# Who issues the up matrices: a second DMA queue for a third of the expert weights

## The chip, the cores and the metric

The kernel runs on one core of one Trainium2 chip. The metric is the device time of one execution, in microseconds (us). The kernel before was timed three times: 1861.2, 1862.55 and 1864.75 us, median 1862.55 us.

## The reference: what is computed

256 tokens of width 1024 pass three layers, all in float32. Layer 1 mixes forgetting attention and a state space model; layer 2 mixes a gated causal convolution and attention to a memory; layer 3 mixes causal attention and attention to the memory. Each layer ends with a mixture of 32 experts, of which each token uses two out of one group:

```
for e in range(N_EXPERTS):
    h = silu(xt @ w_gate[e]) * (xt @ w_up[e])
    y = y + combine[:, e:e + 1] * (h @ w_down[e])
```

An expert of layer 1 has three matrices of 1024 x 256 (1 MB each), an expert of layers 2 and 3 has three of 1024 x 512 (2 MB each). The kernel streams all of them from HBM, whichever tokens were routed where: 101 MB in layer 1 and 201 MB in each of the layers 2 and 3.

## The kernel before, in words

**Steps.** The three mixtures of experts are called e1, e2 and e3. e1 works in 8 steps of 4 experts, e2 and e3 in 16 steps of 2 experts. In every case a step reads 12 MiB of weights: the gate matrices, the up matrices and the down matrices of its experts, 4 MiB of each kind.

**Buffers.** The weights lie in `ring`, 6 slots of 2 MiB. In e1 each slot holds two matrices. Every kind has one place only (`moe_slots`): the up matrices of step n+1 go where the up matrices of step n lie, so a matrix can be loaded once TensorE has used the one before it in its place, and not earlier. `used[hs]` counts the uses of a place, `loaded[hs]` its loads.

**TensorE in a step** (`moe` in the tensor block, lines 765 to 846): the products with the gate matrices into PSUM bank 5 and with the up matrices into bank 6 (both are line 799; `g` is 0 for gate and 1 for up), the gather of the next step's tokens (line 753) with the transposes of h between (lines 808 and 813), the products with the down matrices (line 831), and the scatter to the tokens (line 843). It waits for each kind of matrix just before it uses it (`arrived`), and its last product with a matrix increments `used`.

**SyncE** issues every load of expert weights, in the order of use: `load_group` waits for each `used[hs]` and then issues the load (line 515), gate, up, down, one step after the other. After the last step of a mixture it goes on to the 2 MiB chunks of the next layer's weights (`load_chunk`, line 407), in the same order-keeping way: a chunk waits for the last use of its slot. The first step's matrices are loaded before the mixture starts (`FIRST_LOADS`). All of that is on SyncE's DMA queue, q1 in the profile.

**ScalarE in a step** (lines 1226 to 1234): SiLU of bank 5 when the gate products are done; then a copy of half of the gathered tokens (line 1206); then the copy of the transposed h (line 1232), for which the down products wait; then a copy of half of the down products (line 1234). ScalarE also issues some small loads on a DMA queue of its own (q10): the rows of the norms (lines 1302 and 1320), the memory (line 1306), the router's weights (line 1217).

**VectorE in a step** (`step_`): the one-hot matrices of the next step, SiLU times up (line 1655), the other halves of the copies (lines 1643, 1662) and the copy of the transposed shares (line 1659).

A step that overflows an expert's places has a loop of its own at the end of each mixture; SyncE issues the loads there, before and after.

Of the kernel before, what the change touches and what calls it, by code (L numbers as in the profile page):

```python
# [23 lines left out]
ACT = mybir.ActivationFunctionType  # L24
# [7 lines left out]
T = 256  # L32
# [6 lines left out]
GROUP = {"e1": 4, "e2": 2, "e3": 2}  # L39
CAPS = {e: P // x for e, x in GROUP.items()}  # L40
STEPS = {e: NE // x for e, x in GROUP.items()}
# [42 lines left out]
FIRST_LOADS = {"e1": (0, 1, 2, 3, 4, 5, 6, 7, 8, 9, 10, 11), "e2": (3, 4, 5, 0, 2, 1), "e3": (1, 2, 3, 4, 0, 5)}  # L84
# [8 lines left out]
def _build(ctx, nc, ins, out):  # L93
# [5 lines left out]
    def flag(name):  # L99

        if name not in sems:
            sems[name] = ctx.enter_context(nc.semaphore(name))
        return sems[name]
# [80 lines left out]
    sg = at(5376, 512)  # L184
    hT = at(5888, 4, P)
    og = at(6400, D)
# [58 lines left out]
    psum = ctx.enter_context(nc.psum_tensor("psum", [P, 8, 512], F32))  # L245
# [107 lines left out]
    def full(eng, *name):  # L353

        b, m = plan[name]
        eng.wait_ge(bank_full[b], m + 1)
        return psum[:, b, :]
# [4 lines left out]
    def evacuated(eng, *name):  # L362
# [9 lines left out]
    last_use = {"u": ("u", 1), "q": ("q", 1), "k": ("k", 1), "v": ("v", 1), "glu": ("glu", 1), "pa": ("pa", 3),  # L372
# [7 lines left out]
    loaded = [flag(f"loaded{s}") for s in range(2 * NSLOT)]  # L380
    used = [flag(f"used{s}") for s in range(2 * NSLOT)]
    loads, moe_uses = [0] * (2 * NSLOT), [0] * (2 * NSLOT)
    holder = [None] * NSLOT
    where, moe_loads, moe_used, moe_after = {}, {}, {}, {}
    for part, (names, width) in enumerate(zip(STREAM, (3, NSLOT, NSLOT))):
# [5 lines left out]
        e = f"e{part + 1}"  # L391
        moe_loads[e], moe_used[e], moe_after[e] = list(loads), list(moe_uses), list(holder)
        holder = [None] * NSLOT
        for s in range(2 * NSLOT):
            n = 8 if part == 0 else 16 * (s % 2 == 0)
# [20 lines left out]
    def moe_slots(e, u):  # L416

        if e == "e1":
            return [(hs, 2, u) for hs in (6, 7, 8, 9, 10, 11, 0, 1, 4, 5, 2, 3)]
        return [(2 * w, 2, u) for w in range(6)]  # L420

    def moe_view(e, hs):
        return ring[:, hs // 2, (hs % 2) * 2048:(hs % 2) * 2048 + (2 if e == "e1" else 4) * 1024]
# [36 lines left out]
    SEED = 1  # L460

    def moe_wait(eng, e, name, value):

        eng.wait_ge(flag("moe_" + name), value + (before_layer(e, name) + SEED))
# [9 lines left out]
    OVF_PE = 5  # L474
    OVF_VEC = {e: 2 * x + 7 for e, x in GROUP.items()}

    block = ctx.enter_context(nc.Block())
    small_sem = flag("constants_loaded")
    NSMALL = 3
# [2 lines left out]
    @block.sync  # L482
    def _(sp):

        sp.dma_start(x_sb[:, :, :], ins["x"].rearrange("(h p) d -> p h d", p=P)).then_inc(flag("x_loaded"), 16)
        sp.dma_start(vec[:, :], ins["vec"]).then_inc(small_sem, 16)
        sp.dma_start(wf[:, :, :], ins["wf"]).then_inc(small_sem, 16)
        sp.dma_start(brow[:, :], ins["brow"].partition_broadcast(P)).then_inc(small_sem, 16)
        load_chunk(sp, STREAM[0][0])
        for jj in range(4):  # L490
            r = slice(32 * jj, 32 * jj + 32)
            for c_ in range(2):
                own = ins["b_blk"][c_].rearrange("p (q j) s -> p q j s", q=NQ)[r, :, jj, :]
                sp.dma_start(b_rows[r, c_, :, :], own).then_inc(flag("b_loaded"), 16)
        sp.dma_start(wr[:, :, :], ins["wr"][0]).then_inc(flag("router_w"), 16)
        for c in STREAM[0][1:]:
            load_chunk(sp, c)
        for part, e in enumerate(("e1", "e2", "e3")):
            if part == 0:
                full(sp, "y", NQ - 1)  # L500
            base = moe_used[e]

            X = GROUP[e]
            last = STEPS[e] // 2 - 1

            def load_group(u, step, i):

                for w, (hs, per, at_u) in enumerate(moe_slots(e, u)):
                    sp.wait_ge(used[hs], i * per + (base[hs] + at_u + SEED))
                    load_expert(w, hs, step)  # L510

            def load_expert(w, hs, step):

                expert = step * X + w % X
                sp.dma_start(moe_view(e, hs), ins[e + ("_gate", "_up", "_down")[w // X]][expert, :, :]).then_inc(loaded[hs], 16)


            for w in FIRST_LOADS[e]:
                hs = moe_slots(e, 0)[w][0]
                if moe_after[e][hs // 2]:  # L520
                    full(sp, *last_use[moe_after[e][hs // 2]])
                load_expert(w, hs, 0)
            with sp.Fori(0, last) as i:
                load_group(1, i * 2 + 1, i)
                load_group(0, i * 2 + 2, i + 1)
            load_group(1, STEPS[e] - 1, last)


            after(sp, "vec", e + "_items")
            n = sp.value_load(ovf[0:1, 2 * NOVF:2 * NOVF + 1], min_val=0, max_val=ITEMS[e] // X)  # L530
            with sp.If(n > 0):
                with sp.Fori(0, n) as k:
                    for w, (hs, per, _) in enumerate(moe_slots(e, 0)):
                        expert = sp.value_load(ovf[0:1, bass.ds(k * X + (NOVF + w % X), 1)], min_val=0, max_val=NE - 1)
                        sp.wait_ge(used[hs], moe_used[e][hs] + STEPS[e] // 2 * per + SEED)
                        sp.wait_ge(flag(e + "_ovf_pe"), k * OVF_PE + (2, 2, 4)[w // X])
                        sp.dma_start(moe_view(e, hs), ins[e + ("_gate", "_up", "_down")[w // X]][expert, :, :]).then_inc(
                            flag(e + f"_ovf_loaded{w // X}"), 16)
                sp.wait_ge(flag("moe_sum_ready"), int(e[1]))
            if part < 2:  # L540
                for c in STREAM[part + 1]:
                    load_chunk(sp, c)
        for th, name in enumerate(("x_final0", "x_final")):
            after(sp, "vec", name)
            sp.dma_start(out[th * P:(th + 1) * P, :], x_sb[:, th, :]).then_inc(flag("stored"), 16)
        sp.wait_ge(flag("stored"), 32)
# [614 lines left out]
    def _(ac):  # L1161
# [38 lines left out]
        def moe(e):  # L1200
            F = 2 if e == "e1" else 4
            FW = F * P
            X = GROUP[e]

            def gathered(par):
                act(xg[:, par, 0:4, :], psum[:, 4, :].rearrange("p (k c) -> p k c", k=4), ACT.Copy).then_inc(flag("moe_xgA"), 1)  # L1206

            take_T(e + "xT")

            after(ac, "vec", e + "_gd")  # L1210
            step(act(r_ge, r_gd, ACT.Exp))
            finish(ac, "act", e + "_ge")
            after(ac, "vec", e + "_d21")
            step(act(r_p2, r_d21, ACT.Exp))
            finish(ac, "act", e + "_p2")
            if e != "e3":
                ac.dma_start(wr[:, :, :], ins["wr"][int(e[1])]).then_inc(flag("router_w"), 16)

            moe_wait(ac, e, "gathA", 1)
            gathered(0)  # L1220
            with ac.Fori(0, STEPS[e] // 2) as i:
                for u in range(2):
                    def c(k, per=1):
                        return i * (2 * per) + (u * per + k)

                    hs, per, at_u = moe_slots(e, u)[X - 1]
                    ac.wait_ge(used[hs], i * per + (moe_used[e][hs] + at_u + 1 + SEED))
                    act(sg[:, 0:FW], psum[:, 5, 0:FW], ACT.Silu).then_inc(flag("moe_silu"), 1)  # L1228
                    moe_wait(ac, e, "gathA", c(2))
                    gathered(1 - u)  # L1230
                    moe_wait(ac, e, "T", c(1))
                    act(hT[:, 0:F, :], psum[:, 5, 0:FW].rearrange("p (f c) -> p f c", f=F), ACT.Copy).then_inc(flag("moe_hT"), 1)
                    moe_wait(ac, e, "down", c(1))
                    act(og[:, 0:512], psum[:, 4, :], ACT.Copy).then_inc(flag("moe_outA"), 1)  # L1234
            after(ac, "vec", e + "_items")
            n = ac.value_load(ovf[0:1, 2 * NOVF:2 * NOVF + 1], min_val=0, max_val=ITEMS[e] // X)
            with ac.If(n > 0):
                with ac.Fori(0, n) as k_:
                    ac.wait_ge(flag(e + "_ovf_pe"), k_ * OVF_PE + (OVF_PE + 2))
                    act(sg[:, 0:FW], psum[:, 5, 0:FW], ACT.Silu).then_inc(flag(e + "_ovf_silu"), 1)  # L1240
# [856 lines left out]
```

## Time and profile before

| | |
|---|---|
| profiled execution, its own time | 1863.3 us |
| its span, first to last instruction | 1861.5 us |
| median of the runs | 1862.55 us |
| granted TensorE clock, mean | 0.945 |
| TensorE matmul busy | 1681.8 us, 90% |
| DMA queue of SyncE (q1) | 563.22 MB, 72.7% of 16 engines' span |
| DMA queue of ScalarE (q10) | 6.06 MB, 0.9% |

The profile is of one execution. An engine's busy time is the sum of its instructions' times; the share of busy time is a mean over stages which have different limits, so each stage has to be read by itself. The chain of waits is followed back from the last instruction; a row there has its start, its length and what ran or was waited for. In the timeline, PE is TensorE, SPq and ACTq are the sequencers of SyncE and ScalarE, and in brackets stands how long the engine had been idle and what ended it.

### The profile page before, as it was taken

What the parts mean: (1) busy time and instruction counts of PE and PEld (TensorE: products, weight loads), DVE (VectorE), ACT (ScalarE), POOL (GpSimd) and SP (SyncE); (2) the same over time, 40 slices, a digit from 0 to 9 for tenths busy, and PEclk for the clock granted to TensorE, in tenths of its full rate; (3) what the DMA queues carried; (4) which work ended last, traced back from release to release, by engine and by line L of the source; (5) the groups of instructions that cost most, each with busy time, mean ns of one, the idle gap of its engine ahead of it and who ended that gap; (6) DMA issues with size and microseconds to landing.
All of it is one profiled execution on the core that took longest, in us unless ns stands there. A gap on an engine that the chain in (4) does not pass through costs nothing.

```text
span 1861.5 us, 28764 instructions
## 1 busy us (share of the span) xinstructions
PE 1681.8 (90%) x11768; PEld 892.8 (48%) x11769; DVE 536.0 (29%) x1261; ACT 254.2 (14%) x533; POOL 41.7 (2%) x68
## 2 busy tenths in 40 slices
PE   6778999776869988999999999799889999999996
PEld 4457757443448754344344343485454434434342
DVE  4796323200116733211111111332332111111112
ACT  2002202100011410010011000022211001101010
POOL 6100000000000000000000000000000000000000
PEclk9789999888889988999999999899979999999998
DMA  6222354999994124999999999723139999999993
GB/s 228 90 91 91 125 226 155 422 422 422 421 426 173 68 113 174 424 429 428 428 428 429 428 428 428 307 107 120 56 147 426 427 428 429 428 428 428 428 429 162
DMA packets 49559, 570.03 MB, mean 306 GB/s; under 512 B 5728, under 2 KB 7136, under 8 KB 9184
## 3 DMA queue, kind: packets, MB, share of 16 engines
q1 hardware_dynamic: 47648, 563.22, 72.7%
q10 hardware_dynamic: 1856, 6.06, 0.9%
q8 instruction: 36, 0.59, 0.1%
q14 instruction: 19, 0.16, 0.0%
HBM read 568.21 MB, written 1.05 MB: 306 GB/s over the span
## 4 chain that ended last, share of the span: by engine, by line
PE 67%; DMA 17%; DVE 9%; issue 3%; POOL 2%; PEld 1%; ACT 1%; SPq 1%; PEldq 0%; DVEq 0%; ACTq 0%; POOLq 0%
PE psum L799 23%; DMA ring<-in_e_up 17%; PE psum L831 9%; PE psum L641 8%; PE psum L753 6%; PE psum L843 5%; PE psum L649 3%; PE psum L1128 2%; PE psum L703 2%; PE psum L1084 1%; PE psum L1046 1%; PE psum L683 1%; PE psum L729 1%; DVE arena L1818 1%; PE psum L670 1%
## 5 line engine op out<-in xcount | busy, mean ns | idle before, releaser
L799 PE MATMUL psum<-ring,arena 128*32 128x512 f32 (+2 forms) x5120 | 525.7, 569 | 58.7 <-DMA ring<-in_e_up 39.9
L799 PEld LDWEIGHTS psum<-ring,arena 128*32 128x32 f32 x5120 | 174.4, 115 | 406.2 <-issue 397.1
L831 PE MATMUL psum<-ring,arena 128*32 128x512 f32 (+1 forms) x2304 | 255.5, 594 | 1.9 <-DMA ring<-in_e_down 1.9
L1655 DVE TENSOR_TENSOR arena<-arena,psum 128x512 f32<-128x512 f32 (+1 forms) x40 | 25.4, 634 | 596.4 <-PE psum L799 596.4
L641 PE MATMUL psum<-xT,ring 128*128 128x256 f32 x640 | 148.7, 395 | 4.4 <-ACT xT L1173 2.0
L753 PE MATMUL psum<-arena,x_sb 128*128 128x128 f32 x1088 | 140.3, 284 | 9.2 <-DVE arena L1625 9.2
L753 PEld LDWEIGHTS psum<-arena,x_sb 128*128 128x128 f32 x1088 | 131.1, 198 | 36.2 <-issue 36.2
L843 PE MATMUL psum<-arena 128*128 128x512 f32 x320 | 148.0, 605 | 0.0
L831 PEld LDWEIGHTS psum<-ring,arena 128*32 128x32 f32 x2304 | 70.9, 110 | 157.2 <-issue 157.2
L641 PEld LDWEIGHTS psum<-xT,ring 128*128 128x128 f32 x640 | 126.8, 200 | 25.7 <-issue 7.4
L843 PEld LDWEIGHTS psum<-arena 128*128 128x128 f32 x320 | 57.5, 189 | 90.9 <-issue 90.9
L1662 DVE COPY arena<-psum 128x512 f32<-128x512 f32 x40 | 27.7, 692 | 225.4 <-PE psum L831 225.4
L1228 ACT ACTIVATE arena<-psum 128x512 f32<-128x512 f32 (+1 forms) x40 | 22.2, 554 | 484.8 <-PE psum L799 484.8
L1206 ACT ACTIVATE arena<-psum 128x512 f32<-128x512 f32 x43 | 25.7, 597 | 386.2 <-PE psum L753 386.2
L1643 DVE COPY arena<-psum 128x512 f32<-128x512 f32 x43 | 29.7, 692 | 152.9 <-PE psum L753 152.9
L649 PE MATMUL psum<-ring,xT 128*128 128x512 f32 (+1 forms) x160 | 64.5, 563 | 0.0
L1234 ACT ACTIVATE arena<-psum 128x512 f32<-128x512 f32 x40 | 23.9, 597 | 186.7 <-PE psum L831 186.7
L1946 DVE SCALAR_TENSOR_TENSOR arena<-arena,vec 128x256 f32<-128x256 f32 x120 | 48.4, 478 | 0.0
L649 PEld LDWEIGHTS psum<-ring,xT 128*128 128x128 f32 x160 | 31.0, 195 | 31.5 <-issue 30.3
L641 PE MATMUL psum<-arena,ring 128*128 128x256 f32 x192 | 43.5, 390 | 2.5 <-ACT arena L1289 2.5
L629 PE MATMUL psum<-ident,x_sb 128*128 128x128 f32 x64 | 15.5, 427 | 29.4 <-DVEq L444 29.4
L641 PEld LDWEIGHTS psum<-arena,ring 128*128 128x128 f32 x192 | 37.5, 196 | 8.6 <-issue 3.2
(309 smaller groups left out, 1351.0 us busy)
## 6 DMA issues: line engine op xcount, KB each, us to landing
ring<-in_e_up SPq DMA_DIRECT2D x64, 2048.0 KB, 17.2
ring<-in_e_down SPq DMA_DIRECT2D x64, 2048.0 KB, 15.6
ring<-in_e_gate SPq DMA_DIRECT2D x64, 2048.0 KB, 14.4
ring<-in_stream SPq DMA_DIRECT2D x27, 2048.0 KB, 12.1
ring<-in_e_gate SPq DMA_DIRECT2D x32, 1024.0 KB, 18.8
ring<-in_e_up SPq DMA_DIRECT2D x32, 1024.0 KB, 19.0
ring<-in_e_down SPq DMA_DIRECT2D x32, 1024.0 KB, 20.5
rows<-in_rows ACTq DMA_DIRECT2D x9, 512.0 KB, 6.5
```

The source lines that it names most:

```text
L641: last = mm(psum[:, b, n * T:(n + 1) * T], w[:, k, c * P:(c + 1) * P], rhs[:, k, :], start=(k == 0), stop=(k == K - 1))
L649: last = mm(psum[:, b, 0:c1 - c0], lhs[:, k0 + k, th * P:(th + 1) * P], w[:, k, c0:c1], start=(start and k == 0), stop=(stop and k == K - 1))
L703: last = mm(psum[:, b, n * T:(n + 1) * T], w[:, k, c * P:(c + 1) * P], rhs[:, k, :], start=(k == 0), stop=(k == KD - 1))
L753: last = mm(psum[:, (4, 7)[half], k * P:(k + 1) * P], tok[:, th, (4 * half + k) * P:(4 * half + k + 1) * P], S[:, par, th, :], start=(th = ...
L799: last = mm(psum[r, 5 + g, 0:FW], xg[:, u, k, r], w, start=(k == 0), stop=(k == KD - 1))
L831: last = mm(psum[r, (4, 7)[half], :], hT[:, f, r], w, start=(f == 0), stop=(f == F - 1))
L843: last = mm(psum[:, 2 * th + half, :], SwT[:, th * P:(th + 1) * P], og[:, half * 512:(half + 1) * 512], start=False, stop=False, skip_grou ...
L1128: return mm(psum[:, b, :], yT[:, k, th * P:(th + 1) * P], w3o[k // 4][:, k % 4, hf * 512:(hf + 1) * 512], start=not started, stop=(k == MT ...
L1206: act(xg[:, par, 0:4, :], psum[:, 4, :].rearrange("p (k c) -> p k c", k=4), ACT.Copy).then_inc(flag("moe_xgA"), 1)
L1643: ve.tensor_copy(xg[:, par, 4:8, :], psum[:, 7, :].rearrange("p (k c) -> p k c", k=4)).then_inc(flag("moe_xgB"), 1)
L1662: ve.tensor_copy(og[:, 512:1024], psum[:, 7, :]).then_inc(flag("moe_outB"), 1)
L1946: stt(out=conv[:, n, :], in0=hpad[:, n, bass.ds(i * TAP_STEP + (d + 1), T)], scalar=dw[:, bass.ds(i * TAP_STEP + (d + 1 + n * TAPS), 1)], ...
```

## The change

The code that issues a mixture's loads becomes a function, `load_experts`, which SyncE calls. Its `load_group` leaves out the up matrices. Those are issued by ScalarE, in its own step, after SiLU and before the copy of the gathered tokens, and so on ScalarE's DMA queue. The up matrices of the first step stay with SyncE, and so does all that comes after a mixture. ScalarE's loop is one round (two steps) shorter, and the last two steps stand behind it, since there are no loads to issue in the last step. The order in which TensorE uses the matrices, the places, the sizes and the sources of all loads are as before.

```
+    def load_experts(eng, e):
+        X, base, last = GROUP[e], moe_used[e], STEPS[e] // 2 - 1
+        def load_expert(w, hs, step):
+            expert = step * X + w % X
+            eng.dma_start(moe_view(e, hs), ins[e + ("_gate", "_up", "_down")[w // X]][expert, :, :]).then_inc(loaded[hs], 16)
+        def load_group(u, step, i):
+            for w, (hs, per, at_u) in enumerate(moe_slots(e, u)):
+                if w // X != 1:
+                    eng.wait_ge(used[hs], i * per + (base[hs] + at_u + SEED))
+                    load_expert(w, hs, step)
...
@@ sync engine @@
-                for w, (hs, per, at_u) in enumerate(moe_slots(e, u)):
-                    sp.wait_ge(used[hs], i * per + (base[hs] + at_u + SEED))
-                    load_expert(w, hs, step)
...
+            load_experts(sp, e)
@@ scalar engine @@
-            with ac.Fori(0, STEPS[e] // 2) as i:
+            def step_(u, n, i, loads):
+                hs, per, at_u = moe_slots(e, u)[X - 1]
+                ac.wait_ge(used[hs], i * per + (moe_used[e][hs] + at_u + 1 + SEED))
+                act(sg[:, 0:FW], psum[:, 5, 0:FW], ACT.Silu).then_inc(flag("moe_silu"), 1)
+                if loads:
+                    for x in range(X):
+                        hs, per, at_u = moe_slots(e, u)[X + x]
+                        ac.wait_ge(used[hs], i * per + (moe_used[e][hs] + at_u + 1 + SEED))
+                        ac.dma_start(moe_view(e, hs), ins[e + "_up"][(n + 1) * X + x, :, :]).then_inc(loaded[hs], 16)
+                moe_wait(ac, e, "gathA", n + 2)
+                gathered(1 - u)
+                moe_wait(ac, e, "T", n + 1)
+                act(hT[:, 0:F, :], psum[:, 5, 0:FW].rearrange("p (f c) -> p f c", f=F), ACT.Copy).then_inc(flag("moe_hT"), 1)
+                moe_wait(ac, e, "down", n + 1)
+                act(og[:, 0:512], psum[:, 4, :], ACT.Copy).then_inc(flag("moe_outA"), 1)
+            with ac.Fori(0, STEPS[e] // 2 - 1) as i:
                 for u in range(2):
...
+                    step_(u, i * 2 + u, i, True)
+            for u in range(2):
+                step_(u, STEPS[e] - 2 + u, STEPS[e] // 2 - 1, u == 0)
```

## Rows read from the trace of the kernel before

**Rows 1.** The page: 40 slices of the span, DMA share (tenths) and GB/s.
```profile
DMA  6222354999994124999999999723139999999993
GB/s 228 90 91 91 125 226 155 422 422 422 421 426 173 68 113 174 424 429 428 428 428 429 428 428 428 307 107 120 56 147 426 427 428 429 428 428 428 428 429 162
```

**Rows 2.** Windows: length, busy us (instructions) by engine, granted clock, DMA share, GB/s.
```profile
400.00:450.00 50.00, 34.80 (x338) 20.12 (x339) 4.82 (x10) 4.68 (x9) 0.00 (x0) 0.86 1.01 422
726.00:780.00 54.00, 54.00 (x447) 22.33 (x440) 13.62 (x37) 5.25 (x8) 0.00 (x0) 1.00 0.99 420
840.00:900.00 60.00, 60.00 (x503) 24.11 (x496) 8.90 (x16) 6.44 (x10) 0.00 (x0) 1.00 1.01 428
```

**Rows 3.** Chain of waits: start us, us, what; one step of e2, then the waits.
```profile
919.80 13.87 PE psum L799 x128
933.67 1.98 PE psum L753 x16
938.09 7.00 PE psum L831 x64
945.10 3.63 PE psum L843 x8
948.73 13.87 PE psum L799 x128
...
1050.12 21.69 DMA ring<-in_e_up
1071.93 7.10 PE psum L799 x63
...
1138.16 21.75 DMA ring<-in_e_up
1160.03 7.07 PE psum L799 x64
...
1800.42 21.75 DMA ring<-in_e_up
```

**Rows 4.** Timeline of e1's steps 6 and 7 (start us, us, engine, line).
```profile
490.69 1.77 SPq L515 DMA_DIRECT2D ring<-in_e_gate  x4
495.31 5.90 PE L799 MATMUL psum<-ring,arena 128*32 128x256 f32 x64 [4.60 <-DMA ring<-in_e_up]
501.22 1.76 SPq L515 DMA_DIRECT2D ring<-in_e_up  x4
503.23 0.60 ACT L1206 ACTIVATE arena<-psum 128x512 f32<-128x512 f32 x1 [12.02 <-PE psum L753]
503.72 0.38 ACT L1232 ACTIVATE arena<-psum 128x256 f32<-128x256 f32 x1
505.35 3.64 PE L831 MATMUL psum<-ring,arena 128*32 128x512 f32 x32
508.92 3.70 PE L843 MATMUL psum<-arena 128*128 128x512 f32 x8
515.19 3.66 PE L799 MATMUL psum<-ring,arena 128*32 128x256 f32 x64 [2.58 <-DMA ring<-in_e_gate]
525.13 6.34 PE L799 MATMUL psum<-ring,arena 128*32 128x256 f32 x64 [6.28 <-DMA ring<-in_e_up]
539.18 3.70 PE L843 MATMUL psum<-arena 128*128 128x512 f32 x8
```

**Rows 5.** Timeline of e2's first step: SyncE's issues, and ScalarE's copies.
```profile
724.51 0.88 SPq L515 DMA_DIRECT2D ring<-in_e_gate  x2
731.21 0.81 SPq L515 DMA_DIRECT2D ring<-in_e_up  x2
733.18 0.60 ACT L1206 ACTIVATE arena<-psum 128x512 f32<-128x512 f32 x1 [8.20 <-PE psum L753]
742.64 0.81 SPq L515 DMA_DIRECT2D ring<-in_e_down  x2
```

**Rows 6.** DMA share, 40 slices of 0.75 us, from 715 to 745 us.
```profile
DMA  0000000000000294999999999899999999999999
```

**Rows 7.** Queues from 225 to 228 us: packets, MB, share of 16 engines.
```profile
DMA packets 127, 1.31 MB, mean 436 GB/s; under 512 B 0, under 2 KB 0, under 8 KB 63
...
q1 hardware_dynamic: 64, 1.05, 81.5%
q10 hardware_dynamic: 63, 0.26, 20.9%
```

**Rows 8.** ScalarE's issue of a load: ns min/median/max.
```profile
L1320 ACTq DMA_DIRECT2D rows<-in_rows x8: 335/400/456, 628.6 to 1352.8; - x8
```

**Rows 9.** Who waited for whom: us in total, times, longest us.
```profile
PE psum L799 <- DMA ring<-in_e_up: 39.9, 14, 6.3
...
PE psum L799 <- DMA ring<-in_e_gate: 14.9, 6, 2.6
```

More of the change, by code:

```diff
@@ L475, in _build @@
     OVF_VEC = {e: 2 * x + 7 for e, x in GROUP.items()}
+    def load_experts(eng, e):
[8 more added lines that the diff above has]
+                    load_expert(w, hs, step)
+        for w in FIRST_LOADS[e]:
+            hs = moe_slots(e, 0)[w][0]
+            if moe_after[e][hs // 2]:
+                full(eng, *last_use[moe_after[e][hs // 2]])
+            load_expert(w, hs, 0)
+        with eng.Fori(0, last) as i:
+            load_group(1, i * 2 + 1, i)
+            load_group(0, i * 2 + 2, i + 1)
+        load_group(1, STEPS[e] - 1, last)
     block = ctx.enter_context(nc.Block())
@@ L500, in _ @@
                 full(sp, "y", NQ - 1)
-            base = moe_used[e]
             X = GROUP[e]
-            last = STEPS[e] // 2 - 1
-            def load_group(u, step, i):
-                for w, (hs, per, at_u) in enumerate(moe_slots(e, u)):
-                    sp.wait_ge(used[hs], i * per + (base[hs] + at_u + SEED))
-                    load_expert(w, hs, step)
[L512 to L526, printed above, removed]
+            load_experts(sp, e)
             after(sp, "vec", e + "_items")
@@ L1220, in moe @@
             gathered(0)
-            with ac.Fori(0, STEPS[e] // 2) as i:
-                for u in range(2):
[L1223 to L1234, printed above, removed]
+            def step_(u, n, i, loads):
[14 more added lines that the diff above has]
+            with ac.Fori(0, STEPS[e] // 2 - 1) as i:
+                for u in range(2):
+                    step_(u, i * 2 + u, i, True)
+            for u in range(2):
+                step_(u, STEPS[e] - 2 + u, STEPS[e] // 2 - 1, u == 0)
             after(ac, "vec", e + "_items")
```

## The prediction, made before the changed kernel was run

> **What bounds the kernel now.** I read the page's slices first. Three stretches have the DMA engines at 9 tenths or more and a rate that stands still: 422 GB/s in e1, 428 to 429 in e2 and e3 [rows 1]. Outside them the DMA engines are at a third and the change touches nothing. So everything is decided inside e1, e2 and e3. The windows then say what kind of bound each is [rows 2]: in e1 TensorE is busy 34.8 of 50 us while the DMA engines are full, so e1 waits for weights. In e2 both are full: TensorE 60 of 60 us and DMA 1.01. The chain of waits has to separate these two. A step of e2 takes TensorE 948.73 - 919.80 = 28.93 us and waits for nothing [rows 3]. Its weights are 12.58 MB, at 428.5 GB/s 29.36 us. TensorE is faster by 0.43 us a step, so it starts with a lead (the first step's weights are resident) and eats it. From 1050 us on the chain runs through `DMA ring<-in_e_up`, and the steps then come every 29.36 us (1071.93, ..., 1160.03, three steps on). e3 does the same with its last steps (last such row at 1800.42). In e1 the steps wait about 2.6 us for gate and 4.6 us or more for up [rows 4].
>
> **What the change leaves alone.** The bytes, the places and the moment at which each place becomes free are the same, and the DMA engines have work queued at all times in the three stretches. So the last byte of a mixture arrives when it did before, unless the rate changes. What changes is which bytes come first. Before, one queue delivered in order of issue, which is the order in which TensorE needs them. After, up is on a queue beside gate and down.
>
> **How two queues share.** One place in the trace has both queues full: a weight chunk on q1 (16 KB rows) and the memory on q10 (4 KB rows). Within 3 us q1 moved 64 packets and q10 63 [rows 7]: one for one. The time of one packet is 0.815 x 48 / 64 = 0.61 us on q1 and 0.209 x 48 / 63 = 0.16 us on q10, together 0.77 us for 20 KB on each of 16 engines, which is 427 GB/s: about the rate of q1 alone. So I take: packets alternate, and the sum does not rise. Gate, up and down have rows of equal size, so in the new kernel each queue gets half while both have work. The Trainium skill, page "DMA: Bandwidth & Descriptors", says in "Queues, rings and completion order" that an engine goes round the queues packet by packet. By that rule the halves are the same and so is the sum.
>
> **Times needed.** Issue to first byte: gate was issued at 724.51, the engines start in the slice that ends at 725.5 us, and the slice from 726.25 is half empty [rows 5, 6]; I take 1.5 us, the hole included. Last byte to first product: up of step 12 is the 70th 2.097 MB matrix after the start at 726. 54 us at 420 GB/s and the rest at 428.4 give 1069.7 us; TensorE starts at 1071.9 [rows 2, 3]. That is 2.1 us. Four matrices of e1 (4.19 MB at 422) take 9.93 us, two of e2 9.79 us; call it D.
>
> **e2 and e3.** Let a step's gate products start at 0 and let the step's down matrices arrive at a. Without waits gate is used up at 7.0, up at 13.9, down at 25.4, the next gate starts at 28.9 and the next up must be usable at 35.9, so its last byte must be in at 33.8. Before: after down come gate and up in turn, up is in at a + 2D = a + 19.6, so TensorE waits for nothing as long as a is at most 14.25. After: the next gate has the engines alone from a until up's first byte at 15.4, then half each; gate is in at 2D - 15.4 + 2a. Up then runs alone until down's first byte at 26.9, and shares again; working that through, up is in at 4D - 26.9 + 2a = 12.3 + 2a. It must be in at 33.8, so a may be 10.8 at most. At that a gate is in at 25.8, before its 26.8. So up is again what is waited for, but TensorE has to stand 14.25 - 10.8 = 3.5 us later against the stream of bytes to find its matrices ready. The lead is used up sooner: a starts near 8.5 and grows by 0.43 a step plus about 1 us lost at the start (420 against 428 GB/s over 54 us), so the limit is met at step 3 to 5 and not at 11 or 12. From there both kernels step at 29.36 us. The mixture ends 3.5 us later, once in e2 and once in e3: 7.0 us. Taken in isolation a step can be worth between 0 (engines serve in order of issue) and 9.8 us (up or gate a whole transfer late) for a mixture; I take the value by halves, as the packet row is direct.
>
> **e1.** TensorE needs 5.35 us for gate, 5.85 for up, 4.2 to the start of down, 3.6 for down and 3.7 for the scatter: 22.7 us [rows 4], and a step comes every 29.8. The same bookkeeping: up's first byte at 12.7, gate in at 2D - 12.7 + 2a = 7.2 + 2a, usable 2.1 us later, and this must be 29.8 in a steady step: a = 10.3. Up is then in at 32.6 and usable at 34.7, before 35.2. So the picture of the waits turns over: the wait for up (4.6 us) goes to near nothing, and the wait for gate grows from 2.6 to about 7 us. The end: the last down matrices came at 525.13 - 2.1 + 9.9 = 533.0. Then the last gate starts 10.3 earlier, at 522.7, and the scatter ends 22.7 later, at 545.4. Before it ended at 539.18 + 3.7 = 542.9. That is 2.5 us, with 0 to 7.1 (the whole of the new gate wait) as the ends.
>
> **ScalarE's new work.** An issue takes 0.34 to 0.46 us there [rows 8], on SyncE 0.40 to 0.44 [rows 5]. In e2 two of them end 0.9 us after up is used up, and the next copy (line 1206) may start only 2.0 us after it: hidden, 1.1 us to spare. In e1 four end at 502.98 on SyncE and the copy of line 1206 starts at 503.23; behind it stands the copy of line 1232, done at 504.10, and the down products start at 505.35. So a delay up to 1.2 us is covered, and in e1 TensorE waits for weights anyway. SiLU is issued ahead of the waits and keeps its time. The peeled steps and the longer loop add sequencer work in stretches where ScalarE is idle 12 us in a step. SyncE is freed of work that nobody waited for. I cost all of it at 0; without cover, two slow issues would cost up to 0.5 us in each of 30 steps, 15 us, but nothing shows such issues.
>
> **Sum.** 2.5 + 3.5 + 3.5 = 9.5 us. The later ends go straight on, as each mixture's sum is waited for by VectorE and then TensorE. 1863.3 + 9.5 = 1872.8 for a run like the profiled one; it lay 0.75 us over the median, so 1872.0.
>
> **Rivals.**
> (1) No change, 1862.6 us: the engines finish what was issued first. It needs packets in order of issue; the one-for-one row speaks against it. The Trainium skill, page "DMA: Bandwidth & Descriptors", section "Issuing engines are not separate DMA queues", says that issuing from several engines saves only the sequencer's issue time. Taken as the whole story it gives this rival's time; it says nothing of order, from which my 9.5 us come. Chance 0.12.
> (2) Not slower, by rate: two queues keep the engines fuller. The 3 us with both show 436 GB/s [rows 7], though with packets cut off at the window's edges (one packet of 16 KB more or less on each of 16 engines is 20% of them). Both queues have work from 12.7 to 32.6 us in a step of e1, two thirds, and about half of a step in e2. At 436 in those parts e1 gains 3.2% of 209 us times 0.67, 4.5 us, against 2.5; a step of e2 needs 29.1 us, its drift falls to 0.2 and its waits come to about 1.4 us where they were 2.0. Sum -2.0 - 0.6 - 0.6 = -3.2, so 1859.4. It decides in favour from about 433 GB/s; for over 0.2% faster it needs 437. Chance 0.10.
> (3) Much slower: the change of queue costs rate. Each per cent costs 2.1 us in e1 and 4.7 us each in e2 and e3, which have no lead left to absorb it: 11.5 us on top of the sum, 1883.5. The sum of the packet times (427 GB/s) speaks against it. Chance 0.06.
> (4) The likeliest, halves at the same rate: 0.72, its own range 1867 to 1878.
>
> **Chances and range.** A change of 0.2% (3.7 us) is about what a measurement of this kernel tells from none. Slower by more: nearly all of (4) and (3), 0.77. Same: (1), half of (2): 0.16. Faster: what is left of (2), 0.07. The range reaches down to (1) and up past half of (3): 1862 to 1880.
>
> **What will show it.** In e1 the row of line 799 waiting on in_e_gate should grow from 14.9 us in all to over 40, and that on in_e_up shrink from 39.9 to a few us, those of e2 and e3 [rows 9]. In e2 and e3 the first wait should come between steps 3 and 7, not at 12. The rate stays 422 and 428 in the slices; q10 carries about 155 MB more (28 x 1.05 + 60 x 2.10). Landing times of up get longer or stay (20 us at half rate), those of gate grow by about 7 us in e1. A mixture's end less the start of its first gate: e1 +2.5, e2 +3.5, e3 +3.5. I am wrong if first waits do not move, or if the GB/s row does, or if ScalarE's line 1206 starts later against TensorE's gather and the down products with it.

## The result, and the profile after

The changed kernel takes 1870.88 us (median of 8 runs, 1869.2 to 1876.5), the kernel before 1863.43 us beside it (8 runs, 1861.2 to 1864.75). The ratio is 1.0047 with a 95% interval of 1.0034 to 1.0059: slower by 0.5%, where 1872.0 us was predicted against 1862.55. The profiled execution took 1876.1 us with a span of 1874.2, so it is one of the longer ones (six of the eight lie between 1869.2 and 1871.6 us), and its span is 12.7 us over that of before. What follows about stages rests on it and on a second trace of the same kernel, again of a long execution.

The slices of the page come first (DMA share in tenths, GB/s), with the queues under them. They answer to [rows 1].
```profile
DMA  6222354999993123999999999623139999999993
GB/s 227 90 90 90 124 224 172 422 422 422 422 425 140 68 112 161 423 429 429 428 428 428 429 428 428 290 97 128 50 149 426 428 428 428 429 428 428 429 428 136
...
q1 hardware_dynamic: 34976, 408.03, 52.6%
q10 hardware_dynamic: 14528, 161.26, 20.5%
```
The reader is to see two things. The rate is what it was, 422 GB/s in e1 and 428 in e2 and e3, and the moved bytes are the ones meant: q10 has 161.26 MB where it had 6.06. So the engines work as hard as before and end later.

The waits for matrices, which answer to [rows 9] (total us, times, longest):
```profile
PE psum L800 <- DMA ring<-in_e_up: 57.9, 26, 8.5
...
PE psum L800 <- DMA ring<-in_e_gate: 10.3, 5, 4.0
```
The wait for up is 18 us longer and that for gate 5 us shorter. The chain of waits (start us, us, what) says where the new waits begin; it answers to [rows 3]:
```profile
839.42 13.90 PE psum L800 x127
854.01 21.73 DMA ring<-in_e_up
875.87 7.07 PE psum L800 x64
...
1030.51 21.45 DMA ring<-in_e_up
1052.09 7.10 PE psum L800 x63
1059.88 21.45 DMA ring<-in_e_up
1081.46 7.07 PE psum L800 x64
```
e2 starts at 723.63 here, so the first wait, at 875.87, is in the sixth step (before: in the 13th). The prediction counts steps from 0; in its count these are steps 5 and 12. The steps afterwards come every 29.4 us as before (1081.46 - 1052.09).

From the first gate product to the end of the last scatter of each mixture, in us, from the timelines:

| | e1 | e2 | e3 |
|---|---|---|---|
| before | 224.4 | 464.9 | 464.5 |
| after | 230.4 | 468.1 | 467.9 |
| after, second trace | 229.3 | 468.2 | 468.1 |
| predicted | +2.5 | +3.5 | +3.5 |
| measured, the two traces | +6.0, +4.9 | +3.2, +3.3 | +3.4, +3.6 |

The sum over the first trace is 6.0 + 3.2 + 3.4 = 12.6 of its 12.7 us. The stages between the mixtures keep their lengths (e1's end to e2's start 174.5 us, before 174.3).

### The profile page after: what moved, and what is told of

Same layout as the page of the kernel before. It is cut to its first block, busy times and chain, and to the rows that moved or that the text cites. A ratio compares the mean times of both kernels' runs of the same rounds, so it can differ in the third digit from the quotient of the medians.

```text
span 1874.2 us, 28826 instructions
## 1 busy us (share of the span) xinstructions
PE 1681.7 (90%) x11768; PEld 891.4 (48%) x11769; DVE 536.1 (29%) x1261; ACT 250.5 (13%) x530; POOL 41.6 (2%) x68
## 3 DMA queue, kind: packets, MB, share of 16 engines
q10 hardware_dynamic: 14528, 161.26, 20.5%
## 4 chain that ended last, share of the span: by engine, by line
PE 52%; DMA 31%; DVE 9%; issue 3%; POOL 2%; ACTq 1%; PEld 1%; ACT 1%; PEldq 0%; DVEq 0%; POOLq 0%
DMA ring<-in_e_up 30%; PE psum L800 19%; PE psum L642 8%; PE psum L832 4%; PE psum L754 3%; PE psum L650 3%; PE psum L844 2%; PE psum L1129 2%; PE psum L704 1%; PE psum L1085 1%; PE psum L1047 1%; PE psum L684 1%; ACTq L1231 1%; PE psum L730 1%; DVE arena L1827 1%
## 5 line engine op out<-in xcount | busy, mean ns | idle before, releaser
L800 PE MATMUL psum<-ring,arena 128*32 128x512 f32 (+2 forms) x5120 | 527.2, 568 | 72.0 <-DMA ring<-in_e_up 57.9
L800 PEld LDWEIGHTS psum<-ring,arena 128*32 128x32 f32 x5120 | 173.5, 115 | 421.9 <-issue 412.4
L1652 DVE COPY arena<-psum 128x512 f32<-128x512 f32 x43 | 29.8, 692 | 153.0 <-PE psum L754 153.0
L630 PE MATMUL psum<-ident,x_sb 128*128 128x128 f32 x64 | 15.5, 427 | 29.1 <-DVEq L444 29.1
```

Of the source, the lines that this page charges most:

```text
L800: last = mm(psum[r, 5 + g, 0:FW], xg[:, u, k, r], w, start=(k == 0), stop=(k == KD - 1))
L1652: ve.tensor_copy(xg[:, par, 4:8, :], psum[:, 7, :].rearrange("p (k c) -> p k c", k=4)).then_inc(flag("moe_xgB"), 1)
```

## The experiments

**ScalarE issues the up matrices in e1 alone.**
```
-                if w // X != 1:
+                if w // X != 1 or e != "e1":
...
-                if loads:
+                if loads and e == "e1":
```


> The changed kernel, but ScalarE issues the up matrices in e1 only; in e2 and e3 SyncE issues all. Theory A (two queues share the engines packet for packet, so matrices come in another order than TensorE needs them): e1 ends 5 to 6 us later than before (its first gate to its last scatter 229 to 231 us, before 224.4), because up's first byte comes 3.3 us after its places are free when the other queue is full, and up is then waited for 7 to 8 us a step; e2 and e3 take 464.9 us each as before. Time 1868 to 1870. Rival B (what costs is ScalarE's own issuing work and its peeled loop): e1 has 7 of the 37 steps with issues, so about 1.5 us: 1865. Rival C (rate): a fall of the rate in e1 below 422 GB/s.

Measured 1864.33 us (12 runs, 1861.6 to 1871.5; before 1862.66), ratio 1.0017, 1.0005 to 1.0029. The expected 1868 to 1870 was missed, and the time by itself fits rival B (1865). The 12 executions fall into two groups, seven at 1861.6 to 1864.5 us and five at 1868.2 to 1871.5, so the median stands for the lower group alone. The trace, of an execution of 1863.65 us, speaks against rival B: e1 takes 228.8 us (+4.4, not +1.5), with 47.5 us of waits for up (before 38.3), and e2 and e3 464.6 each, as before. But e2 starts at 717.84 us, before 717.22: the delay is gone by then. The windows (length, busy us by engine, clock, DMA, GB/s) of the 20 us after e1's end show how, first of this kernel:
```profile
548.00:558.00 10.00, 3.67 (x16) 3.27 (x16) 4.39 (x8) 0.86 (x2) 0.00 (x0) 0.67 1.01 424
558.00:568.00 10.00, 9.30 (x43) 8.25 (x44) 2.23 (x3) 9.98 (x33) 0.00 (x0) 0.99 0.64 241
```
and then of the kernel before:
```profile
542.90:552.90 10.00, 3.36 (x16) 3.27 (x16) 3.94 (x6) 0.60 (x1) 0.00 (x0) 0.74 1.02 428
552.90:562.90 10.00, 9.01 (x34) 7.42 (x33) 1.29 (x3) 9.64 (x32) 0.00 (x0) 0.75 0.94 400
```
In the second window TensorE had 0.99 of its clock here and 0.75 before, and did 43 matmuls and not 34. e1 is the stage in which TensorE waits, and its clock goes between its two levels (1.2 and 2.4 GHz) there: 0.86 on average from 400 to 450 us [rows 2]. From e1's end to e2's start this execution took 169.9 us and the one of before 174.3, so it won back 4.4 us there. A later end of e1 is not needed for it. In the single-row kernel below, whose e1 takes 223.7 us, the same window reads
```profile
553.20:563.20 10.00, 9.18 (x43) 8.12 (x44) 2.50 (x5) 9.98 (x33) 0.00 (x0) 1.00 1.02 431
```
and the stretch takes 172.0 us. Of the 13 traces of this document four have a clock of 0.98 or more in that window and a stretch of 169.9 to 172.0 us; the other nine have 0.74 to 0.79 and 173.5 to 174.5 us. What decides the level is not shown. That it also makes the two groups of times is likely, and shown by no trace of the upper group.

**ScalarE issues the up matrices in e2 and e3 alone** (the two conditions turned round).

> The changed kernel, but ScalarE issues the up matrices in e2 and e3 only. Theory A: e1 takes 224.4 us as before, e2 and e3 468.1 each (3.2 us more), the first wait for up comes in step 4 of e2 and not in step 12. Time 1869.5 to 1870.5. Rival B: about 6 us more, spread evenly over the steps, with the step of TensorE longer than 28.93 us before the first wait for a matrix.

Measured 1869.88 us (before 1862.66), ratio 1.0032, 1.0019 to 1.0045. e1 224.3 us, as before; e2 469.2, e3 469.4 (+4.3, +4.9), one us over what was expected, with waits from the fifth step of e2 on (step 4 when counted from 0, as expected). In medians this part of the change costs 7.2 us and the part in e1 1.7, together 8.9 where the whole has 7.5; an interval of such a ratio is some 5 us wide. In the traces of the changed kernel e1 has a larger share, 6.0 of 12.6 us.

**Small loads from ScalarE, all matrices from SyncE.**
```
+                    ac.wait_ge(flag("extra"), n * (16 * X) + 16 * extra_before[e])
...
-                        ac.dma_start(moe_view(e, hs), ins[e + "_up"][(n + 1) * X + x, :, :]).then_inc(loaded[hs], 16)
+                        ac.dma_start(extra[:, x, :], ins[e + "_up"][(n + 1) * X + x, :, 0:64]).then_inc(flag("extra"), 16)
```


> SyncE issues all matrices on its queue as before. ScalarE waits for the same uses and issues as many loads in the same place of its step, but of 256 bytes a partition each, into a tile that nobody reads. Theory A: no change, 1863.4 (the order of the matrices is as before; the small loads are 3 MB in all, under 0.1 us a step on the engines). Rival B: the whole of the loss, 1871. If ScalarE's issuing takes time from TensorE, the down products start later than 4.2 us (e1) or 4.4 us (e2) after the up products end.

Measured 1870.31 us, ratio 1.0038, 1.0025 to 1.0051. My expectation of no change was wrong, and taken alone this run speaks for rival B. But B's sign is absent: in the timeline of e1 the down products start 4.20 us after the first gather matmul (508.47 - 504.27), and before it was 4.2 us too (505.35 - 501.14). In e2 it is 4.43 us, before 4.42. ScalarE's copy of line 1210 comes when TensorE's gather is done. What is longer is the step that waits for weights: 29.6 us in e2 (before 29.36), and in e1 30.25 from one start of the up products to the next (before 29.82). So two small loads of 128 rows cost the full engines 0.2 us and four 0.4: 0.11 us each.
```profile
504.27 2.05 PE L757 MATMUL psum<-arena 128*128 128x128 f32 x16
504.34 1.75 SPq L486 DMA_DIRECT2D ring<-in_e_up  x4
504.40 1.80 ACTq L1237 DMA_DIRECT2D extra<-in_e_up  x4
506.16 0.38 PE L812 MATMUL psum<-ident,arena 128*128 128x128 f32 x2
506.36 0.60 ACT L1210 ACTIVATE arena<-psum 128x512 f32<-128x512 f32 x1 [14.14 <-PE psum L757]
...
508.47 3.64 PE L835 MATMUL psum<-ring,arena 128*32 128x512 f32 x32
```

The expectation of no change had a mistake in its sum. It put 3 MB of small loads at under 0.1 us a step. At 422 to 428 GB/s 3 MB are 7 us, nearly the whole loss: 0.31 us in each step of e1 with four loads of 33 KB, 0.15 in each step of e2 and e3 with two. About 0.08 of the 0.11 us of a load are thus its bytes at the rate of the long rows, and the rest is what its short rows cost more.

**The same with one row a load.**
```
-                        ac.dma_start(extra[:, x, :], ins[e + "_up"][(n + 1) * X + x, :, 0:64]).then_inc(flag("extra"), 16)
+                        ac.dma_start(extra[0:1, x, :], ins[e + "_up"][(n + 1) * X + x, 0:1, 0:64]).then_inc(flag("extra"), 16)
```


> As the kernel with small loads from ScalarE, but each small load is one row of 256 bytes (one packet) and not 128 rows. The number of issues, waits and the peeled loop of ScalarE are those of the changed kernel; the matrices come from SyncE's queue in order. Theory A, amended: what made the small loads dear was 128 packets each on full engines (a step of e2 29.6 and not 29.36 us, one of e1 30.45 and not 29.8), so with one packet the steps are back at 29.4 and 29.8 us and the time at that of the kernel before, 1862 to 1864. Rival B (issuing on ScalarE costs by itself): still about 1870.

Measured 1863.05 us (11 runs; before 1863.75), ratio 0.9998, 0.9990 to 1.0007. ScalarE's waits, its issues and its peeled loop are all there, and they cost nothing that is measured (the interval reaches to 0.07%, 1.3 us). This rules out rival B for the 7.5 us and for the run before it: there the cost was what the loads moved, 128 rows each, and not their issue. The 30.45 us that the expectation gives for a step of e1 is 30.25 when measured between the starts of the up products.

**Gate in the place of up on ScalarE's queue.**
```
-                if w // X != 1:
+                if w // X != 0:
...
-                        hs, per, at_u = moe_slots(e, u)[X + x]
+                        hs, per, at_u = moe_slots(e, u)[x]
```


> The changed kernel with the gate matrices on ScalarE's queue (issued after SiLU) in place of the up matrices, which stay with down on SyncE's. The same bytes on two queues, the same work on ScalarE. Theory A, with the sharing replayed step by step: e1 0.5 to 2 us later than before, since gate is the first needed and is issued first; it and not up takes part of up's and down's share; its waits move to gate and down. e2 and e3 2.5 us later each, with the late waits on gate. Time 1868 to 1870, 1 to 3 below the kernel with up on the second queue. Rival B: the same as the changed kernel, 1871. Rival C (a rate lost by two queues): the same as the changed kernel too.

Measured 1869.42 us, ratio 1.0034, 1.0022 to 1.0046. e1 takes 224.0 us (-0.4), e2 468.3, e3 468.1 (+3.3, +3.6). The time is in the expected range, but it is too near that of the changed kernel to separate the theories; the stages and the waits do. The waits of the whole run:
```profile
PE psum L832 <- DMA ring<-in_e_down: 51.1, 7, 9.3
PE psum L800 <- DMA ring<-in_e_gate: 14.3, 18, 4.1
PE psum L800 <- DMA ring<-in_e_up: 3.2, 5, 1.6
```
In e1 TensorE now waits for down (51.1 us in all seven steps), which had 1.9 us in three, and for gate only 5.1 us. e1 was expected 0.5 to 2 us later than before and is not later; that gate on the second queue costs e1 less than up does (+6.0) was right. e2 and e3 came out one us above the expected 2.5. Rivals B and C, by which e1 would be the same as in the changed kernel, do not give this.

**Half of the up matrices on ScalarE's queue** (`range(X // 2, X)` in ScalarE's loop, the others with SyncE).

> The changed kernel, but only half of a step's up matrices on ScalarE's queue (the second half), the first half on SyncE's between gate and down. Theory A, replayed: less is out of order, e1 ends 0 to 1 us later than before (ups arrive together with gate, the waits move to gate, 45 us in all), e2 and e3 2 us later each. Time 1865 to 1868. If the loss went with the presence of a second queue alone it would be the changed kernel's 1871.

Measured 1865.97 us (10 runs; before 1863.84), ratio 1.0010, 1.0000 to 1.0020. e1 224.0 us, e2 467.3, e3 466.4 (+2.3, +1.9). In e1 the waits went to gate (33.2 us) and down (21.9), not to gate alone. With half of the up matrices on the second queue, less than a third of the loss is left. So it does not go with the presence of a second queue alone.

**Down on ScalarE's queue**, issued behind its last copy of a step.
```
...
                act(og[:, 0:512], psum[:, 4, :], ACT.Copy).then_inc(flag("moe_outA"), 1)
+                if loads:
+                    for x in range(X):
+                        hs, per, at_u = moe_slots(e, u)[2 * X + x]
+                        ac.wait_ge(used[hs], i * per + (moe_used[e][hs] + at_u + 1 + SEED))
+                        ac.dma_start(moe_view(e, hs), ins[e + "_down"][(n + 1) * X + x, :, :]).then_inc(loaded[hs], 16)
```


> The changed kernel with the down matrices on ScalarE's queue (issued at the end of its step) and gate and up on SyncE's. Theory A, replayed: e1 ends 5 to 6 us later than before with all of its waits on up (50 us), since down takes half from the gate and up that follow it; e2 and e3 2.7 to 3.4 us later each. Time 1869 to 1876, like the changed kernel.

Measured 1880.56 us (4 runs, 1876.0 to 1882.2), ratio 1.0096, 1.0080 to 1.0113: above the range expected. The profiled execution is its fastest. In it e1 takes 233.1 us (+8.7, expected 5 to 6; it waits 65.4 us for up), e2 469.0 and e3 468.3 (+4.1, +3.8). The kind of wait was right, the size too small, and the further 5 us of the other executions are in no trace. Their mean clock was 0.941 to 0.942 and that of the profiled one 0.945, whose stretch from e1 to e2 is one of the four short ones (171.9 us).

**Up matrices in halves, with rows half as long.**
```
+        eng.dma_start(view[:, 0:n], src[:, 0:n]).then_inc(loaded[hs], 16)
+        eng.dma_start(view[:, n:2 * n], src[:, n:2 * n]).then_inc(flag(f"second{hs}"), 16)
```


> The changed kernel, with every up matrix loaded as two halves whose rows are half as long (4 KB in e1, 8 KB in e2 and e3), gate and down as before; TensorE waits for both halves. Theory A with sharing packet for packet: the second queue then gets one byte for two of the first while both have work. Replayed: e1 ends 17 us later than in the changed kernel (waits for up of 8 to 9 us a step plus a period over 30 us), e2 and e3 1 to 2 us later each. Time 1885 to 1895. Rival D (the queues share by bytes or by time, not by packet): about 1875, the changed kernel plus what the shorter rows cost in rate, which the kernel with halves on SyncE's queue shows.

> The up matrices in halves as in the kernel with half rows, but all issued by SyncE in order on its one queue. It has the cost of shorter rows alone: e1's rows of 8 KB move at 422 GB/s and rows of 16 KB at 428, so a third of the bytes at 422 costs 0.14 us a step in e2 and e3, and rows of 4 KB in e1 perhaps 0.3 us a step. Time 1866 to 1869 in both theories.

Measured: 1894.14 us on ScalarE's queue (ratio 1.0170, 1.0156 to 1.0185) and 1867.42 on SyncE's (1.0021, 1.0012 to 1.0031). e1 takes 242.2 us, 12 more than in the changed kernel where 17 were expected; e2 and e3 471.0 each, 3 more where 1 to 2 were. The shorter rows alone cost 3.7 us, so 27 us come with the second queue, where rows of full length cost it 7.5. The DMA view of 10 us of e1 in which both queues are full, 452 to 462, says why (packets, MB, share):
```profile
q1 hardware_dynamic: 381, 2.74, 65.9%
q10 hardware_dynamic: 384, 1.44, 36.0%
```
381 packets against 384, and 2.74 MB against 1.44. The queues get equal numbers of packets, whatever a packet holds, so the queue with rows half as long gets about half the bytes of the other, a third of all. By bytes or by time (65.9% against 36.0%) they are not equal: rival D is out.

Not all of it is order. From 330 to 540 us, nearly all of e1, the rate is lower too, first with the halves on ScalarE's queue and then on SyncE's:
```profile
330.00:540.00 210.00, 133.24 (x1334) 72.42 (x1332) 25.91 (x60) 15.54 (x30) 0.00 (x0) 0.87 1.00 406
330.00:540.00 210.00, 151.63 (x1447) 86.18 (x1449) 27.33 (x63) 15.85 (x32) 0.00 (x0) 0.87 1.02 417
```
406 GB/s against 417 over 210 us are, as an estimate, 5 to 6 of the 15.5 us by which e1 differs between these two (242.2 and 226.7). Why the rate falls here, and does not in the changed kernel, is open.

**One queue, e1's matrices in pairs.**
```
+                pair = step * 2 + w % X // 2
+                sp.dma_start(ring[:, hs // 2, :], ins["e1_pairs"][w // X][pair, :, :]).then_inc(loaded[hs], 16)
```


> The kernel before, one queue, with e1's matrices laid out in pairs in HBM so that one load of 2 MB with rows of 16 KB brings two matrices. If e1's 422 GB/s comes from its rows of 8 KB, the rate in e1 is 428 and a step 29.4 us and not 29.8, so e1 ends 3 us sooner: 1860, under both kernels. If it comes from something else, no change: 1863.

Measured 1859.26 us (8 runs; before 1863.75), ratio 0.9972, 0.9961 to 0.9982: faster than both kernels. Its GB/s row, with the rows of 16 KB in e1:
```profile
GB/s 229 91 91 91 125 227 148 428 429 429 428 427 166 59 113 191 425 428 429 428 428 428 429 428 429 300 109 118 56 148 425 428 429 429 428 428 429 429 428 171
```
e1 has 428 GB/s where it had 422, and takes 221.3 us (-3.1). A load of a pair has rows twice as long and is twice as large, so half as many are issued. Which of the two gives the rate, this run does not tell.

**The changed kernel again.**

> The changed kernel once more, for a second trace of it, since its profiled execution took 1876.1 us and most others 1869 to 1872. Theory: e2 and e3 again take 468 us each from the first gate to the last scatter; e1 takes 228 to 231; what differs by 4 to 6 us between executions lies between e1's end and e2's start, where a later e1 meets TensorE's granted clock in another place (before 174.3 us, in one execution of the kernel with e1's up matrices alone on the second queue 169.9). Time 1869 to 1872.

Measured 1873.18 us (4 runs, two at 1870.8 and 1871.2, two at 1875.2; before 1863.84), ratio 1.0050, 1.0033 to 1.0066: 1.2 us above the expected range. The profiled execution was again a long one (1875.2 us); its stages are in the table above and agree with the first trace. Between e1's end and e2's start lie 173.9 us. An execution of 1870 us was not caught in a trace, so what it does otherwise stays open.

## Why the prediction was right, and which term was off

**Sharing.** The prediction rested on one stretch of the trace before. In the changed kernel the stretches are long, and show the same. First the issue, at 388.43, up's places being free since 388.28 (382.36 + 5.91). Then the queues from 388 to 391 us, from 391 to 392, and in 3 us with both full, 452 to 455:
```profile
388.43 1.89 ACTq L1231 DMA_DIRECT2D ring<-in_e_up  x4
```
```profile
q1 hardware_dynamic: 168, 1.25, 99.6%
...
q1 hardware_dynamic: 61, 0.40, 96.8%
q10 hardware_dynamic: 4, 0.03, 7.8%
...
q10 hardware_dynamic: 80, 0.66, 52.3%
q1 hardware_dynamic: 82, 0.61, 48.6%
```
82 packets and 80, 0.61 and 0.66 MB in 3 us: halves, at 421 GB/s together. (The prediction's packet times give 425 GB/s and not the 427 written there, which changes nothing.) The Trainium skill, page "DMA: Bandwidth & Descriptors", section "Queues, rings and completion order", says that an engine goes round its queues packet by packet. The equal counts here and in the half-row kernel agree with it; how many rows an engine takes in one turn they do not tell. The Trainium skill, same page, section "Issuing engines are not separate DMA queues", says that issuing from several engines saves only the sequencer's issue time. That agrees with the rate, 422 and 428 GB/s as before. The time still changed, by 7.5 us, since the order of arrival did.

**e2 and e3.** The step held. Up is in later than in a single queue, so TensorE has to stand further behind the stream to find it ready. The first wait came in step 5 by the prediction's count (said: 3 to 7), the steps then take 29.4 us, and each mixture ends 3.2 to 3.6 us later (said: 3.5). With the same loads the kernel with e2 and e3 alone had 4.3 and 4.9, so the size is good to about one us.

**e1.** Here the sum was 2.5 us and the traces have 6.0 and 4.9. The term that was mis-sized is "issue to first byte", 1.5 us. It was read where the engines were idle. With the other queue full the first packets of q10 come at 391.9 us, 3.5 us behind the issue and 3.6 behind the free place. The prediction's own bookkeeping turns with 3.5 us: up's first byte comes at 14.7 and not 12.7, up is in at 34.6 and usable at 36.7, where TensorE wants it at 35.2. So up and not gate is what ends the wait. The forecast that e1's waits turn over to gate (over 40 us in all) was wrong: up has 51.7 of its 57.9 us there, and gate has 10.3.

It is not ScalarE's queue that starts slowly. In the kernel with gate on it, the first gate load of e1 meets idle engines, and q10 has its first packets 1.0 us after the issue (nothing until 322.65 us, then the second line):
```profile
321.75 2.49 ACTq L1231 DMA_DIRECT2D ring<-in_e_gate  x4
q10 hardware_dynamic: 81, 0.66, 91.5%
```
And SyncE's queue is as slow when it is empty and q10 is full. In e2 of the changed kernel down is issued at 777.97; the next lines are the queues from there to 781.3 and from 781.3 to 783:
```profile
777.97 0.81 SPq L484 DMA_DIRECT2D ring<-in_e_down  x2
q10 hardware_dynamic: 90, 1.43, 99.9%
...
q1 hardware_dynamic: 29, 0.48, 65.2%
q10 hardware_dynamic: 21, 0.28, 38.3%
```
The trace of before had the number. A small load of ScalarE, on the line that [rows 8] shows for its issue time, was issued beside a full q1, and q10 moved nothing until 692.4 us (first row of queues), at least 3.2 us later:
```profile
689.18 0.82 ACTq L1320 DMA_DIRECT2D rows<-in_rows  x2
q1 hardware_dynamic: 83, 1.36, 98.4%
...
q10 hardware_dynamic: 90, 0.37, 60.7%
q1 hardware_dynamic: 19, 0.05, 7.7%
```

The timeline shows when the 6.0 us are lost. First the kernel before, then the changed one:
```profile
318.50 7.11 PE L799 MATMUL psum<-ring,arena 128*32 128x256 f32 x128 [1.29 <-DVE arena L1643]
346.23 5.35 PE L799 MATMUL psum<-ring,arena 128*32 128x256 f32 x64 [5.62 <-DMA ring<-in_e_up]
```
```profile
318.79 7.11 PE L800 MATMUL psum<-ring,arena 128*32 128x256 f32 x128 [1.29 <-DVE arena L1652]
351.44 6.01 PE L800 MATMUL psum<-ring,arena 128*32 128x256 f32 x64 [4.75 <-DMA ring<-in_e_up]
357.59 1.89 ACTq L1231 DMA_DIRECT2D ring<-in_e_up  x4
...
370.82 3.66 PE L800 MATMUL psum<-ring,arena 128*32 128x256 f32 x64 [1.97 <-DMA ring<-in_e_gate]
...
382.36 5.91 PE L800 MATMUL psum<-ring,arena 128*32 128x256 f32 x64 [7.87 <-DMA ring<-in_e_up]
```
The first up matrices that have to be loaded are used 32.65 us after the mixture's start and not 27.73: 4.9 us are lost in this one step, in which up no longer follows gate alone but shares with gate and down. After that the up products come every 30.0 us (351.44 to 531.17, six steps) and before every 29.8 (346.23 to 525.13), 0.8 us more in all. The prediction had a steady step only, and neither this first one nor the steps that could win it back. An estimate by replaying the eight steps, with the prediction's halves, its D, its 2.1 us and its times of the products, gives 2 to 3 us for e1 with a start of 1.5 us and about 6 us with 3.0 to 3.5. In both the first loaded step loses most; with 1.5 us TensorE gets part of it back. No run changes the start-up time alone, so that it makes the difference rests on this replay.

**The sum.** 9.5 us were predicted, 7.5 is the difference of the medians and 12.7 that of the two traces. That the total came so near is in part luck: e1 was forecast 2.4 to 3.5 us too small, and TensorE's clock behind e1 can win 4.4 us back, which the prediction did not have. 12.6 less 4.4 would be 8.2 us, near the 7.5 of the medians; no trace of such an execution of the changed kernel shows it.

**ScalarE's work at 0.** Right: four issues take 1.89 us (SyncE 1.76), the copy of gathered tokens starts 0.2 us after the gather (390.44, the gather ending at 390.25) and the down products no later than before (392.40 - 388.20 = 4.20 us), and the single-row loads measured no change.

**The rivals.** No change fell with the result (ratio at least 1.0034), a higher and a lower rate with the GB/s row.

## What to carry to other kernels

Where transfers are consumed in a fixed order and the DMA engines are full, one queue that issues in that order is worth keeping: here a second queue brought no rate (422 and 428 GB/s as before) and gave half of it to what was needed later. Before a load is moved to another engine's queue, ask whether anybody waits for the issuing itself (here nobody did), and how far behind the stream the consumer must stand to find each transfer ready. A start-up time read on idle engines (1.0 us) is not the one under load (3.3 to 3.5 us), and a small load of the old kernel can already show the second.

## What the runs showed of the hardware

Two full queues got equal numbers of packets: 381 and 384 in 10 us, with rows of 8 and 4 KB, so 2.74 and 1.44 MB. A queue's first packets came 1.0 us after the issue on idle engines and 3.3 to 3.5 us after it while the other queue filled them, for SyncE's queue and for ScalarE's. A load of 128 rows of 256 bytes cost full engines 0.11 us, of which its 33 KB at the full rate are 0.08; one of a single row cost nothing that could be measured. Loads of 2 MB with rows of 16 KB moved at 428 GB/s and loads of 1 MB with rows of 8 KB at 422, and the layout in HBM gave that back (4.5 us of median, e1 shorter by 3.1).
